# A relative-position table laid over 128 partitions and made ahead of the first keys, padded scratch rows, and loads put in order of use

**Profiler page.** The page is one execution under the profiler, slowest core; times in us unless marked ns, Lnnn a source line. Parts: engine busy times, 40 slices in busy tenths (PEclk is TensorE's granted clock), DMA queues, the critical chain, the costliest instruction groups (busy, mean ns, idle before and its releaser), DMA issues. The chain is left out here.

```text
span 488.7 us, 7755 instructions; the slowest of 8 cores (458.3 to 488.7 us)
## 1 busy us (share of the span) xinstructions
PE 384.6 (79%) x3252; PEld 332.1 (68%) x3252; DVE 186.5 (38%) x440; ACT 152.0 (31%) x273; POOL 69.6 (14%) x81
## 2 busy tenths in 40 slices
PE   2389999101784993798989999789877979999996
PEld 1267678101673883576767788688765979999995
DVE  1155767800375562121110533603354264503135
ACT  2344333300431230432203334415636263311110
POOL 0000005100022325235623331000000000000000
PEclk9979999655596996889989999979978899999999
DMA  7996545882448564234643765512163200030153
GB/s 171 323 326 215 206 172 66 35 229 58 138 125 282 180 210 130 86 115 146 176 140 100 224 205 192 207 52 86 7 231 111 85 1 1 1 113 2 33 154 119
DMA packets 23355, 66.59 MB, mean 136 GB/s; under 512 B 5611, under 2 KB 7787, under 8 KB 23287
## 3 DMA queue, kind: packets, MB, share of 16 engines
q1 hardware_dynamic: 15832, 44.43, 27.3%
q0 software_dynamic: 6880, 21.51, 18.1%
q10 hardware_dynamic: 608, 0.15, 0.2%
HBM read 63.35 MB, written 2.72 MB: 135 GB/s over the span
## 5 line engine op out<-in xcount | busy, mean ns | idle before, releaser
L1409 PE MATMUL proj<-yT,raw 128*128 128x136 f32 x512 | 68.3, 292 | 34.6 <-DMA raw<-w_in 33.5
L1409 PEld LDWEIGHTS proj<-yT,raw 128*128 128x128 f32 x512 | 64.9, 200 | 40.4 <-issue 38.2
L1421 PE MATMUL proj<-Wh,hT 128*128 128x256 f32 (+1 forms) x288 | 88.0, 305 | 0.0
L1422 PE MATMUL proj<-Wl,hT 128*128 128x256 f32 (+1 forms) x288 | 83.3, 289 | 1.3 <-issue 1.2
L1423 PE MATMUL proj<-Wh,hT 128*128 128x256 f32 (+1 forms) x288 | 83.2, 289 | 0.5 <-issue 0.5
L1421 PEld LDWEIGHTS proj<-Wh,hT 128*128 128x128 f32 (+1 forms) x288 | 53.2, 185 | 5.2 <-issue 3.8
L1422 PEld LDWEIGHTS proj<-Wl,hT 128*128 128x128 f32 (+1 forms) x288 | 53.3, 185 | 4.5 <-issue 3.4
L1423 PEld LDWEIGHTS proj<-Wh,hT 128*128 128x128 f32 (+1 forms) x288 | 53.3, 185 | 2.3 <-issue 1.1
L1050 DVE TENSOR_TENSOR Wl<-raw,Wh 128x1024 fp32r<-128x1024 f32 x13 | 15.9, 1225 | 65.5 <-ACT Wh L762 65.5
L1430 PE MATMUL proj<-hT,Wh 128*128 128x344 f32 (+2 forms) x112 | 39.5, 353 | 0.0
L1431 PE MATMUL proj<-hT,Wh 128*128 128x344 f32 (+2 forms) x112 | 38.2, 341 | 0.0
(11 more groups left out here) (245 smaller groups left out, 612.8 us busy)
## 6 DMA issues: line engine op xcount, KB each, us to landing
raw<-w_in SPq DMA_DIRECT2D x37, 512.0 KB, 4.6
raw<-w_mod SPq DMA_DIRECT2D x16, 512.0 KB, 8.1
raw<-w_gate SPq DMA_DIRECT2D x8, 512.0 KB, 4.2
region<-x_pre SPq DMA_DIRECT2D x8, 448.0 KB, 14.0
raw<-w_early SPq DMA_DIRECT2D x8, 384.0 KB, 3.9
region<-up_scratch POOLq DMA_DIRECT2D x4, 448.0 KB, 4.4
region<-w_keys SPq DMA_DIRECT2D x8, 192.0 KB, 9.8
raw<-w_late SPq DMA_DIRECT2D x2, 512.0 KB, 4.5
```

Source lines behind the costliest of these rows:

```text
L1409: ins = mm(bank[:, 0:OS], left, x, start=(n == 0), stop=(n == len(tiles) - 1))
L1421: mm(out, hT[:, k, 0, tok], wh, start=(k == 0), stop=False)
L1422: mm(out, hT[:, k, 0, tok], wl, start=False, stop=False)
```

**Timings so far.**

- time, median of 3 runs: 487.86 us (487.77 to 491.43)
- profiled execution, its own time: 490.49 us
- its span, slowest core (core 0): 488.7 us
- spans of the 8 cores: 488.7, 480.6, 481.5, 485.8, 458.3, 464.2, 469.4, 459.0 us
- PE, DVE, ACT, POOL busy: 79%, 38%, 31%, 14% of the span
- PE busy, 40 slices of 12.2 us, in tenths: 2389999101784798993989799789877979999996
- DMA share, same slices: 7996545882448564234643765512163200030153
- moved by DMA: 66.59 MB, mean 136 GB/s

**Task.**

```python
def t5_bucket(dist):
    d = jnp.maximum(dist, 0)
    large = MAX_EXACT + (jnp.log(jnp.maximum(d, 1).astype(jnp.float32) / MAX_EXACT)
                         / math.log(MAX_DIST / MAX_EXACT) * (N_BUCKETS - MAX_EXACT)).astype(jnp.int32)
    large = jnp.minimum(large, N_BUCKETS - 1)
    return jnp.where(d < MAX_EXACT, d, large)
...
        s = jnp.einsum('bqhcd,bkhcd->bchqk', qb, k) * scale
        bias = jnp.moveaxis(rel_table.astype(jnp.float32)[t5_bucket(qp[:, None] - k_pos[None, :])], -1, 0)
        s = jnp.where(causal, s.astype(jnp.float32) + bias, -jnp.inf)
        p = jax.nn.softmax(s, axis=-1)
        a = p[:, 0] - lam * p[:, 1]
...
    mod = jax.nn.silu(c.astype(f32)) @ w_ada.astype(f32) + b_ada.astype(f32)
    shift, scale, gate = jnp.split(mod, 3, axis=-1)
    h = rms_norm(x, norm_w) * (1.0 + scale[:, None]) + shift[:, None]
    proj = (h.astype(x.dtype) @ w_in).astype(f32)
```

**Change tried.** The one-hot product gets a weight of 128 columns (the table of 4 heads, repeated 32 times), so that partition p holds the table of head p mod 4. Its five pieces go to five PSUM banks of `work` before the first key matmuls, which now wait for the copies out of these banks. The scratch arrays have the head inside the row index: each partition writes its own rows, 4 rows of 1 KB for `own_scratch` and one row of 4,288 bytes (before: 8 of 4,252) for `sample_scratch`, whose rows now lie at multiples of 4,352 bytes. The buckets and the table come first in the load queue; tokens, constants and own tokens move behind the weights of their step. The other three side jobs stand behind steps 3, 5 and 6, and the squares of tokens move one step back.

```diff
--- before.py
+++ after.py
@@ -64,7 +64,8 @@
 TABW = NTAB // TCH
 assert TABW * TCH == NTAB
 SWIDE = DOWN - 192
-SPITCH = SWIDE + QS
+SROW_W = -(-(SWIDE + QS) // 16) * 16
+SPITCH = SROW_W + 16
 
 
 C_ID, C_ONE, C_BLK, C_SL, C_WM, C_SO, C_LC = 0, 128, 256, 384, 640, 640 + 32 * NL, 672 + 32 * NL
@@ -170,7 +171,8 @@
 IN_TURN = (0, 1, 2, 3, 4, 5, 6, 7, 9, 8, 10, 11, 12)
 SPLITS = [[q for q, b in enumerate(BLOCKS) if UNITS[b[2]][0] in ("tok", "pre", "all")][n] for n in IN_TURN]
 
-SIDE = (("table", 0), ("own", 0), ("table", 1), ("table", 2), ("tokens", 0), ("tokens", 1), ("table", 3), ("table", 4))
+SIDE = tuple(("table", n) for n in range(TCH)) + (("own", 0), ("tokens", 0), ("tokens", 1))
+SIDE_AFTER = {3: TCH, 5: TCH + 1, 6: TCH + 2}
 
 W_SLOT = (0, 1, 2, 3, 0, 2, 3, 2, 0, 3, 1, 2, 3)
 
@@ -331,8 +333,8 @@
 
 
     up_d = nc.dram_tensor("up_scratch", [H, UP], F32, kind="Internal").ap()
-    sample_d = nc.dram_tensor("sample_scratch", [H, 32 * SPITCH], F32, kind="Internal").ap()
-    own_d = nc.dram_tensor("own_scratch", [H, P, 2 * P], F32, kind="Internal").ap()
+    sample_d = nc.dram_tensor("sample_scratch", [32, H * SPITCH], F32, kind="Internal").ap()
+    own_d = nc.dram_tensor("own_scratch", [P, H, 2 * P], F32, kind="Internal").ap()
     cache_k = a["cache_k"].rearrange("l n (t s) h d -> (l n t) (s h d)", s=2)
     cache_v = a["cache_v"].rearrange("l n t h d -> (l n t) (h d)")
 
@@ -395,7 +397,7 @@
 
 
     s0 = Carve(region, 0, H * OS)
-    sig_c, lamv, lamp, rel = s0(2 * KT_N), s0(4, DH), s0(2, DH), s0(H)
+    sig_c, lamv, lamp, rel = s0(2 * KT_N), s0(4, DH), s0(2, DH), s0(P)
     tab = region[:, H * OS:H * OS + NTAB]
     rsx = region[:, at_b + KA * PRE:at_c]
     s1 = Carve(region, at_c, RW - KT_N * PRE)
@@ -540,25 +542,22 @@
             sp.dma_start(wkr[:, k % WKR, :], a["w_keys"][k]).then_inc(wk_in[k % WKR], 16)
 
         sp.dma_start(par[:, :], a["par"]).then_inc(par_in, 16)
-        load(0)
-        load(1)
-        tokens(0)
-        keys(0)
         sp.dma_start(rel[0:33, :], a["rel"]).then_inc(hot_in, 16)
         sp.dma_start(hot[0:33, :], a["buckets"]).then_inc(hot_in, 16)
-        tokens(1)
-        load(2)
-        load(3)
-        keys(1)
-        sp.dma_start(cst[:, :], a["constants"]).then_inc(cst_in, 16)
-        sp.dma_start(xo[:, :, :], a["x_own"]).then_inc(xo_in, 16)
-        for k in range(2, KT_N):
-            if k <= KT_N // 2:
-                tokens(2 * k - 2)
-                tokens(2 * k - 1)
+        for k in range(KT_N):
             load(2 * k)
             load(2 * k + 1)
+            if k == 0:
+                tokens(0)
+            elif k <= KT_N // 2:
+                tokens(2 * k - 1)
             keys(k)
+            if k and 2 * k < KT_N:
+                tokens(2 * k)
+            if k == 1:
+                sp.dma_start(cst[:, :], a["constants"]).then_inc(cst_in, 16)
+            if k == 2:
+                sp.dma_start(xo[:, :, :], a["x_own"]).then_inc(xo_in, 16)
 
         for l in range(N_ADA, N_LOADS):
             load(l)
@@ -569,12 +568,12 @@
                 sp.wait_ge(s["kt_ok"], KA)
                 for m in range(4):
                     for gr in range(2):
-                        rows, first = bias_s[32 * m:32 * m + 32, gr, :], sample_d.offset + (2 * gr + m // 2) * 32 * SPITCH + QS - 1
+                        rows, first = bias_s[32 * m:32 * m + 32, gr, :], sample_d.offset + (2 * gr + m // 2) * SPITCH + QS - 1
                         sp.dma_start(rows[:, 0:TAIL - 32].rearrange("p (n k) -> p n k", k=64),
-                                     bass.AP(sample_d.tensor, first, [[SPITCH - 1, 32], [2 * PAGE, (TAIL - 32) // 64], [1, 64]])
+                                     bass.AP(sample_d.tensor, first, [[H * SPITCH - 1, 32], [2 * PAGE, (TAIL - 32) // 64], [1, 64]])
                                      ).then_inc(bias_s_in, 16)
                         sp.dma_start(rows[:, TAIL - 32:TAIL],
-                                     bass.AP(sample_d.tensor, first + (TAIL - 32) // 32 * PAGE, [[SPITCH - 1, 32], [1, 32]])
+                                     bass.AP(sample_d.tensor, first + (TAIL - 32) // 32 * PAGE, [[H * SPITCH - 1, 32], [1, 32]])
                                      ).then_inc(bias_s_in, 16)
             if l == load_of("split", 9):
 
@@ -622,14 +621,16 @@
                                         ).then_inc(v_in[slot_n], 16)
 
 
-        pool.wait_ge(s["side_ok"], KT_N)
+        pool.wait_ge(s["side_ok"], TCH)
         pool.wait_ge(s["wa_used"], KT_N)
         pool.dma_start(up_d, tab[0:H, DOWN:DOWN + UP]).then_inc(tab_out, 16)
-        pool.dma_start(own_d, spread(tab[0:H, DMAX - P:DMAX + P], 1, P)).then_inc(tab_out, 16)
+        pool.dma_start(bass.AP(own_d.tensor, own_d.offset, [[2 * P, P], [P * 2 * P, H], [1, 2 * P]]),
+                       spread(tab[:, DMAX - P:DMAX + P], 1, H)).then_inc(tab_out, 16)
         for i in range(4):
 
-            pool.dma_start(bass.AP(sample_d.tensor, sample_d.offset + i * QS * (SPITCH - 1), [[32 * SPITCH, H], [SPITCH, QS], [1, SWIDE]]),
-                          spread(tab[0:H, 64 * i:64 * i + SWIDE], 1, QS)).then_inc(tab_out, 16)
+            back = i % 2 * QS
+            pool.dma_start(bass.AP(sample_d.tensor, sample_d.offset + i * QS * (H * SPITCH - 1) - back, [[SPITCH, 32], [1, SROW_W]]),
+                           tab[32 * i:32 * i + 32, 64 * i - back:64 * i - back + SROW_W]).then_inc(tab_out, 16)
 
         pool.wait_ge(s["xl_ok"], KT_N)
         for n in range(KVR):
@@ -660,8 +661,8 @@
                 pool.wait_ge(s["a_biased"], 4 * (h - 1))
             pool.dma_start(bias[:, h % 2, 0:PRE], bass.AP(up_d.tensor, up_d.offset + h * UP,
                                                           [[1, P], [1, PRE]])).then_inc(bias_in[h % 2], 16)
-            pool.dma_start(bias[:, h % 2, PRE:SEQ], bass.AP(own_d.tensor, own_d.offset + h * P * 2 * P + P,
-                                                            [[2 * P - 1, P], [1, P]])).then_inc(bias_in[h % 2], 16)
+            pool.dma_start(bias[:, h % 2, PRE:SEQ], bass.AP(own_d.tensor, own_d.offset + h * 2 * P + P,
+                                                            [[H * 2 * P - 1, P], [1, P]])).then_inc(bias_in[h % 2], 16)
             pool.wait_ge(bias_in[h % 2], 32 * (h // 2 + 1))
             nc.gpsimd.tensor_tensor(bias[:, h % 2, 0:PRE], bias[:, h % 2, 0:PRE], negm[:, 0:PRE], ALU.add).then_inc(s["bias_ok"], 1)
         pool.wait_ge(s["v_ok"], v_count(VB, 1, NT))
@@ -717,7 +718,7 @@
             act.wait_ge(s["side_t"], m + 1)
             what, n = SIDE[m]
             if what == "table":
-                act_fn(tab[0:H, TABW * n:TABW * n + TABW], proj[0:H, 1, 0:TABW], ACT.Copy).then_inc(s["side_ok"], 1)
+                act_fn(tab[:, TABW * n:TABW * n + TABW], W[:, n, 0:TABW], ACT.Copy).then_inc(s["side_ok"], 1)
             elif what == "own":
                 act_fn(rso, proj[:, 1, 0:OS], ACT.Ln, bias=epsc, scale=1.0 / DM).then_inc(s["side_ok"], 1)
                 act.wait_ge(s["side_ok"], m + 1)
@@ -729,6 +730,8 @@
                     act.wait_ge(s["side_ok"], m + 1)
                     act_fn(rsx, rsx, ACT.Exp, scale=-0.5).then_inc(s["rsx_ok"], 1)
 
+        for m in range(3):
+            side(m)
         for k in range(KT_N):
 
             act.wait_ge(wk_in[k % WKR], 16 * (k // WKR + 1))
@@ -737,18 +740,22 @@
             act.wait_ge(s["amp_ok"], k + 1)
             act_fn(hT[:, k, 0, 0:PRE], xp[:, k, :], ACT.Identity, scale=amp[:, k, 0:1])
             act_fn(hT[:, k, 0, PRE:PRE + 2], shf[:, k, :], ACT.Copy).then_inc(s["xh_ok"], 1)
-            if k:
-                side(k - 1)
-            if k < KT_N // 2:
-                x_sq(2 * k)
-                x_sq(2 * k + 1)
             if k == 0:
+                side(3)
+                side(4)
+                x_sq(0)
+            elif k <= KT_N // 2:
+                x_sq(2 * k - 1)
+                if 2 * k < KT_N:
+                    x_sq(2 * k)
+            if k - 1 in SIDE_AFTER:
+                side(SIDE_AFTER[k - 1])
+            if k == 2:
                 act.wait_ge(xo_in, 16)
                 act_fn(sqo, flat(xo[:, :, :]), ACT.Square).then_inc(s["sqo_ok"], 1)
             if k == 2:
                 act.wait_ge(s["lbm_ok"], 2)
                 act_fn(lame, lamd, ACT.Exp).then_inc(s["lbe_ok"], 1)
-        side(KT_N - 1)
 
         def split(n):
             l = load_of("split", n)
@@ -989,12 +996,12 @@
             tt(hT[:, k, 1, PRE:PRE + 2], shf[:, k, :], hT[:, k, 0, PRE:PRE + 2].bitcast(F32), ALU.subtract).then_inc(s["xl_ok"], 1)
             if k < KT_N - 1:
                 modulation(k + 1)
-            if k < KT_N // 2:
-                add_square(2 * k)
+            if 0 < k <= KT_N // 2:
+                add_square(2 * k - 1)
             if k < KT_N - 1:
                 amps(k + 1)
-            if k < KT_N // 2:
-                add_square(2 * k + 1)
+            if 0 < 2 * k < KT_N:
+                add_square(2 * k)
             if k == 1:
```

(25 more changed lines are left out.)

**Outcome.** The kernel now needs 7.1% less time.

The changed kernel takes 453.82 us (median) against 488.07 us for the kernel before, measured side by side: a ratio of 0.929 (95% interval 0.924 to 0.933), 34 us less. The slowest core's span in the profile fell from 488.7 to 451.6 us; every core gained between 28 and 44 us.

The account below looks back on a forecast made before the run. The prediction took TensorE's wait for w_in beside slow scratch writes as the main limit. It summed 487.9 - 27 (second stage) - 6 (first stage) + 2 (later stages) = 457 us, 8 times in 10 between 444 and 470.

Parts of the forecast that it names:

- The writes are slow for two reasons: Second stage: scratch writes slow from 4 source partitions and unaligned rows; from 128 partitions, aligned, 1.06 MB takes under 10 us.
- The hole closes not wholly: Second stage, TensorE's 33.3 us wait for w_in: 6.5 MB at about 250 GB/s still need 26 us; 27 us saved.
- The half-speed clock: Second stage, behind the wait for w_in: clock at 0.50, its removal counted as part of the 27 us saved.
- The first stage saves 6 us: Five table jobs leave TensorE's loop, 5 us; step 1's weights about 2 us sooner; buckets cost 1 to 2; net 6.
- Later stages give back 2 us: Later stages depend on cache gathers, the slowest core waits there for values: 2 to 3 us lost, 2 counted.
- the three terms: Second stage 27 us saved, first stage 6 us saved, later stages 2 us lost.
- The rival: Writes slow for packet count or all cores writing at once: wait stays, 489 us; slower by over 1%: 0.02.

**Why the prediction was right, and where its reasons were not.**

The prediction said 457 us (444 to 470), and the kernel takes 453.8 us, from 488.1. Direction, main stage and size were right. One of its two causes was not, the limit that it saw for the rest of the hole was not, and the small terms were off.

**The main cause.** The table of bias values lay in partitions 0 to 3, and 1.07 MB of scratch rows were read out of these four neighbours, each row many times over. They took 47 us from issue to end, 23 GB/s. (The prediction took GpSimd's wait for them, 38.5 us, for their time in flight.) Meanwhile the DMA engines were counted 82% busy at 41 GB/s (92 to 100 us of the kernel before), and TensorE waited 33.3 us for weights. With the table in 128 partitions, the writes in their new form and nothing else changed, the kernel took 458.5 us, 29.7 of the 34 us. With the whole change but the rows read from partitions 0 to 3, it took 477.6 us; with the rows read from partitions 0, 5, 10 and 15, again only four, 455.7 us. So neither the number of partitions nor how often each is read costs the 22 us between the two, but that the four are neighbours.

This is what the Trainium skill states on its page "SBUF — State Buffer", section "Door 1: The DMA port swizzle": four neighbouring partitions share one of 16 ports through which DMA reaches the memory, and bandwidth depends on how many ports the partitions reach. The traces agree: the write time went from 47.2 us for partitions 0 to 3 to 13.5 and 14.1 us for 4 and for 16 partitions that lie in four such groups. By the 435 GB/s for 16 ports of the page "DMA: Bandwidth & Descriptors" (section "Where 436 GB/s comes from"), one port would give 27 GB/s and the writes 39 us, an estimate; the measured 23 GB/s and 47 us are a little worse.

**The writes are slow for two reasons, 4 partitions and unaligned rows.** Half wrong. Rows of 4,252 bytes off the 64-byte grid, from 128 partitions, took 455.0 us, 1 us more than the aligned ones, and aligned rows from partitions 0 to 3 still took 47 us. The alignment is worth next to nothing here. The prediction could not tell the two apart from the trace, and its sum didn't need it. That the writes would take under 10 us was right: 7.4 at most on the slowest core, 9.1 on another.

**The hole closes not wholly: behind the first own projection 6.5 MB at 250 GB/s, 26 us, still have to be moved, and 27 us are saved.** The size is near, the reason is not. Counted from the start of the writes at 79 us, 26 us end at 105, 27.5 us behind the first own projection (77.5) and 30 us before the 135 us of the kernel before; the prediction took off only 27 and gave no reason for the other 3. Measured, the stretch fell from 57.6 to 27.4 us, 30.2 us saved. That 27.4 and 27.5 agree is luck, as transfers don't limit the stretch any more: 5.3 MB move in it, at 195 GB/s and 62% busy engines, none of them from 88 to 92 us. The writes, issued at 64.5 instead of 79.4 us under the key matmuls, are over when it starts. TensorE works 20.9 of the 27.4 us, waits 4.1 us for a square on ScalarE and 2.4 us for weights. The half-speed clock, which the prediction counted in, gave back little. Behind the hole the granted clock was 0.50, the lower level of 1.2 GHz, and a block of 16 matmuls took 3.97 us, against 1.97 in the five blocks ahead of the hole. But now the clock falls as well, to 0.81 from 74 us on and to 0.50 from 91 to 95 us, and TensorE's busy time in the stretch went only from 21.4 to 20.9 us.

**The first stage saves 6 us: 5 from five table jobs that leave the loop, 2 from the earlier weights of step 1, less 1 to 2 for the buckets.** The sum was near, 5.5 us, and its terms were not. Step 0's modulation began at 11.20 us instead of 8.17, 3.0 us later and not 1 to 2. What comes last there is the load of its weights, behind the buckets, and not the table jobs: TensorE is through with the first two of them at 9.85 us and waits 1.3 us more for the weights. In the first 6 us the loads ran at 87 GB/s instead of 161. Step 1's modulation began 0.7 us sooner, not 2. It starts right behind the last two table jobs (16.03 to 19.36 us), so these and not its weights come last there. These two jobs take 3.3 us, where a table job later in the stage of the kernel before took 0.92; why they are slower, no run shows. From step 3 on the loop became only 0.7 us shorter (37.2 to 36.5 us): the table jobs left it, but the own tokens' sum (2.02 us) moved into it, and TensorE waits 1.5 us for VectorE there. The main saving lies between steps 1 and 3, 20.2 to 16.1 us, where the own tokens' sum and a table job went and the granted clock rose from 0.83 to 1.00 (20 to 40 us).

**Later stages give back 2 us, since they hang on the cache gathers.** No run shows such a loss: from the first token projection to the end the slowest core took 1.4 us less, and the other three of its die 1.3 to 3.7 less. In the spans the three terms miss by 0.5 us too much and by 3.2 and 3.4 us too little, 6.1 together (37.1 against 31). In the measured times only 3 of them are left (34 against 31), since the profiled execution of the kernel before was 2.4 us above its median.

**The rival: if the writes are slow for their number of packets, or for what all cores write at once, the wait stays.** The answer is in the two runs with four source partitions: the same 6,880 packets and all cores writing at once in both, 47.2 us in one and 13.5 us in the other. Neither was the cost.

**What moving the work earlier is worth.** With the writes as slow as ever but started 10 to 15 us earlier, the kernel still gained 10.6 us (488.2 to 477.6; by the interval of the ratio, 8 to 14). With the writes fast, the same reordering added 4.7 us (458.5 to 453.8). The two parts of the change overlap, and their gains alone (29.7 and 10.6) add up to more than the whole (34).

How the slow copies hold back the weights is shown in part. The slowest block of weights issued between 60 and 85 us (core 1) took 29.8 us to land with the source in partitions 0 to 3, 10.4 us with the four partitions apart, 10.6 us with partitions 0 to 15 and 5.8 us with all 128. The packets themselves were slow: from 72 to 78 us with partitions 0 to 3 (core 1) GpSimd's queue moved 30 packets, 0.13 MB, which took 74% of the time of the 16 engines, about 2.4 us for a packet of 4 KB, an estimate from these figures. With the source in partitions 0 to 15 it moved 109 packets, 0.40 MB, in 4 us (66 to 70 us, 98%), about 0.57 us each. So it was not a few engines working at full rate: most of them were held by slow packets. That these packets stand in line at what the four partitions share, and the weights behind them, is the likeliest reading; no run takes the two apart. No run counts the DMA engines that carry a copy. Splitting the outer dimension on the DRAM side into 4 pieces left time and packets as they were (455.3 us), and the two runs with four source partitions have the same outer dimension of 4, so their 22 us don't come from it.

**What to carry to other kernels.**

Where DMA engines are counted busy but move little (here 82% at 41 GB/s), look at the partitions that the transfers of that time touch, before their size or alignment. A small table that is written out many times over should be made in all partitions, or at least in partitions that lie in different groups of four: in the changed kernel with four source partitions a step of 5 instead of 1 was worth 22 of 477.6 us. A slow transfer off the critical path still sets the time, when it shares the engines with the loads that the critical path waits for.

**What the runs showed of the hardware that was not expected.**

- Partitions 0 to 3 gave 23 GB/s as a source, partitions 0, 5, 10 and 15 gave 79 GB/s, with the same packets.
- A packet of 4 KB out of partitions 0 to 3 held its DMA engine for about 2.4 us, one out of partitions 0 to 15 for about 0.57 us, an estimate from packets and busy share.
- Sixteen partitions in four neighbouring groups were no faster than four partitions in the same groups (14.1 and 13.5 us).
- Rows off the 64-byte grid in DRAM, from 128 partitions, cost no time of the kernel that can be told from noise: 455.0 against 453.8 us.
- The packet count of the software queue follows the source pattern: 6,880 with 4 source partitions, 6,112 with 16 or 128, whatever the alignment.
